# Transposes of x as its tiles are scaled, the next block's x inside the last down pass, and a later place for the phase tables

**Profiler page.** How to read it: one execution, slowest core, us unless ns; L and a number is a source line. 1 busy time by engine, 2 the same in 40 slices (tenths; PEclk the granted TensorE clock), 3 DMA queues, 4 the chain that set the end, 5 groups by cost and what they waited for, 6 DMA issues and landing times.

```text
span 2528.0 us, 33477 instructions
## 1 busy us (share of the span) xinstructions
PE 2453.4 (97%) x11642; PEld 2014.3 (80%) x11642; DVE 1733.4 (69%) x2579; ACT 762.2 (30%) x1479; POOL 851.4 (34%) x689
## 2 busy tenths in 40 slices
PE   6999999999999999999989999999999999999997
PEld 5777788888788888878868877888888888887886
DVE  6945355646899999889850244556468888887896
ACT  4125313312333333332231252142123333333222
POOL 2321222360355555533223222224403333334221
PEclk9999999999999999999999999999999999999999
DMA  6233343351244344598522124424411222227873
GB/s 193 90 103 92 113 152 107 114 211 59 92 145 140 130 143 139 189 349 306 189 74 100 55 80 138 138 95 144 181 67 75 76 83 85 81 75 260 312 239 134
DMA packets 154856, 350.58 MB, mean 139 GB/s; under 512 B 20424, under 2 KB 37608, under 8 KB 154744
## 3 DMA queue, kind: packets, MB, share of 16 engines
q1 hardware_dynamic: 116896, 269.28, 31.0%
q10 hardware_dynamic: 37848, 79.80, 9.1%
HBM read 268.82 MB, written 80.21 MB: 138 GB/s over the span
## 4 chain that ended last, share of the span: by engine, by line
PE 89%; DVE 8%; ACT 1%; issue 1%; ACTq 0%; POOL 0%; DVEq 0%; POOLq 0%
PE ps L480 28%; PE ps L482 27%; PE ps L481 27%; PE ps L2136 1%; PE ps L2122 1%; PE ps L2071 1%; PE ps L2060 1%; DVE act_lo L1364 1%; PE ps L2139 1%; PE ps L2137 1%; PE ps L1980 0%; DVE glu_y L1608 0%; DVE ybr_lo L1613 0%; PE ps L2051 0%; PE ps L1959 0%
## 5 line engine op out<-in xcount | busy, mean ns | idle before, releaser
L480 PE MATMUL ps<-act_hi,w_hi 128*128 128x512 f32 x832 | 334.1, 402 | 12.7 <-DVE act_lo L1364 7.1
L785 POOL CAST slot_hi<-pair_raw 128x512 fp32r<-128x512 f32 x220 | 201.9, 926 | 393.2 <-PE ps L482 306.4
L742 POOL CAST w_hi<-w_raw 128x1024 fp32r<-128x1024 f32 x72 | 78.2, 1086 | 741.9 <-PE ps L482 727.9
L482 PE MATMUL ps<-act_hi,w_lo 128*128 128x512 f32 x832 | 327.7, 394 | 0.0
L481 PE MATMUL ps<-act_lo,w_hi 128*128 128x512 f32 x832 | 326.7, 393 | 0.0
L480 PE MATMUL ps<-act_hi,slot_hi 128*128 128x512 f32 x704 | 274.3, 390 | 1.7 <-DVE pre L1726 1.4
L481 PE MATMUL ps<-act_lo,slot_hi 128*128 128x512 f32 x704 | 273.9, 389 | 0.0
L482 PE MATMUL ps<-act_hi,slot_lo 128*128 128x512 f32 x704 | 273.9, 389 | 0.0
L480 PE MATMUL ps<-act_hi 128*128 128x512 f32 x616 | 240.8, 391 | 5.6 <-DVE act_lo L1775 5.6
L481 PE MATMUL ps<-act_lo,act_hi 128*128 128x512 f32 x616 | 240.3, 390 | 0.0
L482 PE MATMUL ps<-act_hi,act_lo 128*128 128x512 f32 x616 | 240.2, 390 | 0.0
(11 more groups left out here) (335 smaller groups left out, 5036.0 us busy)
## 6 DMA issues: line engine op xcount, KB each, us to landing
w_raw<-in_wu SPq DMA_DIRECT2D x88, 512.0 KB, 3.4
pair_raw<-in_wu SPq DMA_DIRECT2D x88, 512.0 KB, 4.1
step_f<-ff SPq DMA_DIRECT2D x88, 512.0 KB, 5.3
ff<-z SPq DMA_DIRECT2D x44, 512.0 KB, 2.6
gates<-junk ACTq DMA_DIRECT2D x64, 256.0 KB, 2.0
sig<-gates ACTq DMA_DIRECT2D x32, 512.0 KB, 5.5
tbl_o<-tables ACTq DMA_DIRECT2D x32, 384.0 KB, 3.4
step_w<-in_wu SPq DMA_DIRECT2D x22, 512.0 KB, 6.5
```

Source lines behind the costliest of these rows:

```text
L480: nc.tensor.matmul(out, lh, rh, start=first, stop=False, skip_group_check=onto)
L482: return nc.tensor.matmul(out, ll, rh, start=False, stop=last, skip_group_check=onto)
L742: nc.gpsimd.tensor_copy(hi, w_raw[b][:, :]).then_inc(hi_made, 1)
L785: nc.gpsimd.tensor_copy(slot_hi[j][:, :, :], src).then_inc(slot_half[KIND[j]], 1)
```

**Timings so far.**

| what | value |
|---|---|
| median of runs | 2524.95 us |
| profiled execution, its span | 2529.75 us, 2528.0 us |
| TensorE matmuls, busy | 2453.4 us, 97% of the span |
| VectorE, ScalarE, GpSimd busy | 69%, 30%, 34% |
| chain that ended last | TensorE 89%, VectorE 8%, ScalarE 1% |
| 20 to 40 us: matmuls busy, granted clock | 17.21 us, 0.91 |
| 40 to 60 us: the same | 17.40 us, 0.91 |
| 130 to 140 us: the same | 6.05 us, 0.66 |
| 1280 to 1290 us, 1290 to 1300 us: the same | 6.83 us, 0.97; 8.03 us, 0.86 |
| 1310 to 1320 us: the same | 8.02 us, 0.83 |
| VectorE on the phase tables, six groups | 5.4 + 5.3 + 4.1 + 4.0 + 3.3 + 3.2 = 25.3 us |
| VectorE busy, 150 to 180 us | 1.17 us |
| VectorE busy, 1240 to 1260 us, 1260 to 1280 us | 10.41 us, 13.58 us |

**Computes.**

```python
h = rms_norm(x, norm_mix)
q, k, v, u, g = split(h @ w_in)                  # 512 | 128 | 128 | 512 | 2 x 1024
branch_a = window_attention(q, k, v, sinks, bias) @ w_attn_branch
branch_b = s5_mixer(u, lam, log_dt, b, c, d, w_glu, b_glu) @ w_ssm_branch   # complex diagonal recurrence
g_a, g_b = split(sigmoid(g))
x = x + (g_a * branch_a + g_b * branch_b) @ w_out
h = rms_norm(x, norm_ffn)
z = causal_dwconv(h @ w_up, conv_w, conv_b)      # width 3, 2 x 2816 channels
val, gate = split(z)
x = x + (gelu(gate) * val) @ w_down
out = rms_norm(x, norm_final)
```

**Modification.**

- Transposes: one wait per scaled tile, and six banks filled tile by tile; two banks follow. Block 1's first half of x is transposed and split in the last down pass, one tile after each of steps 34 to 41. Steps from 33 on keep their operands in the upper columns of `act_hi` and `act_lo`.
- The first two projections wait for each low part in place of all eight, and use other banks. The weights' first low part waits until x is scaled.
- The loads of the recurrence's inputs go from ScalarE's queue to SyncE's, behind x; a small square root runs on ScalarE ahead of the squares of x.
- Phase tables behind the output tables, once the input tables are stored; the first-order products in two parts between projections 17, 18 and 19; gate(0) ahead of the transposes of v.
- Step 1's high and low parts ahead of the last convolution work.

```diff
+        def proj_bank(n):
+            return {1: 0, 2: 1}.get(n, n % 2)
+        def x_bank(blk, h, k):
+            return 4 + k % 4 if blk and h == 0 else (4, 5, 6, 7, 2, 3, 4, 5)[k]
+        def made_at(t, n):
+            late = t - 3 * PAIRS_K
+            return (t % 4, n) if late < 0 else (2 + late // 2 % 2, late % 2)
+        def used_for(t):
+            return t - 2 if t == 3 * PAIRS_K else t - 3
...
@@ gpsimd split
+                if later:
+                    pool.wait_ge(xn_ready, HK)
@@ scalar
-            for o, i in s5_loads:
-                act.dma_start(o, i).then_inc(s5_in, 16)
+            act.wait_ge(chain_p, 1)
+            copy(stat_x["std"][:, HK:], kprev[:, 0:HK], func=ACT.Sqrt)
...
+                        value_hi(1)        # in the last period, behind value_hi(0)
...
+                    if blk + 1 < BLOCKS and t >= X_STEP + 3:
+                        transposed_hi(blk + 1, 0, t - X_STEP - 3, t - X_STEP - 2)
@@ vector
-            norm_x(0, 1)
             dve.wait_ge(s5_in, 16 * N_S5_IN)
             exp_of(s["dt"], ldt[:, :])
+            norm_x(0, 1)
...
-            (the phase tables, then set_dve += 1)
             ... input tables, output tables ...
+            dve.wait_ge(set_out, 16)
+            while n < NCH:
+                some = PAIRS if n * PAIRS <= HALF else HALF // n
+                for a in range(0, PAIRS, some):
+                    ...
+                    cmul(tcs[:, p, 0, n:2 * n], tcs[:, p, 1, n:2 * n], ...)
+                n *= 2
+            dve.sem_inc(set_dve, 1)
...
+                    else:
+                        step_lows(1)       # last period, ahead of near(0), far(0)
...
+                    if blk + 1 < BLOCKS and t >= X_STEP + 3:
+                        transposed_lo(blk + 1, 0, t - X_STEP - 3, t - X_STEP - 2)
@@ tensor
             def transposes(blk, h):
-                    if k == 0:
-                        pe.wait_ge(xn_ready, blk * 8 + 4 * h + 4)
+                if h:
+                    pe.wait_ge(act_ready, blk * 24 + KD)
+                if blk:
+                    pe.wait_ge(dn_evac, blk * ADDS)
+                for q in range(4):
+                    pe.wait_ge(xn_ready, blk * 8 + 4 * h + q + 1)
+                    for k in range(6):
+                        ins = turned(blk, h, k, q)
+                        if q == 3:
+                            ins.then_inc(tr_done, 1)
+                for k in range(6, KD):
+                    ...
+            def next_transposed(blk, k):
+                if k == 0:
+                    pe.wait_ge(xn_ready, blk * 8 + 4)
+                    pe.wait_ge(dn_evac, (blk - 1) * ADDS + 24)
+                if k >= 4:
+                    pe.wait_ge(act_ready, blk * 24 + k - 3)
+                for q in range(4):
+                    ins = turned(blk, 0, k, q)
+                ins.then_inc(tr_done, 1)
...
             def proj(n):
-                    if blk and n < 3:
-                        pe.wait_ge(dn_evac, blk * ADDS)
+                    if blk and n in (0, 2):
+                        pe.wait_ge(dn_evac, blk * ADDS - 3 + n // 2)
+                    for k in range(KD):
+                        if n < 2:
+                            pe.wait_ge(act_ready, blk * 24 + 8 * n + k + 1)
+                        ins = three(...)
...
+                gate(0)                    # ahead of the transposes of v
...
+                    if blk == 0 and 17 <= n < 19:
+                        s5_first_order(2 * n - 34, 2 * n - 32)
```

More of the change, by code:

```diff
@@ L60 @@
 CHUNK = 2
+X_STEP = 34
 RAW = 5
@@ L503, in build @@
         t_a, t_b = place(80, ("t_a", [PAIRS * STEP * SC]), ("t_b", [PAIRS * STEP * SC]))
+        t_c, t_d = place(112, ("t_c", [HALF]), ("t_d", [HALF]))
         kmat, = place(80, ("kmat", [PAIRS, 2, P]))
@@ L551, in store_state_output @@
             def store_state_output():
-                sp.wait_ge(set_dve, 5)
+                sp.wait_ge(set_dve, 4)
                 for g in range(2):
@@ L695, in _ @@
                     load(0, 0, 0)
-                    load_x(sp, 0, 2, 4)
+                    load_x(sp, 0, 2, 3)
                     load(0, 1, 1)
+                    load_x(sp, 0, 3, 4)
+                    for o, i in s5_loads:
+                        sp.dma_start(o, i).then_inc(s5_in, 16)
                     for o, i in loads:
@@ L736, in _, with split @@
             nc.gpsimd.memset(carry[:, :, :], 0.0).then_inc(chain_p, 1)
-            def split(n_slot, n_all, b, hi, lo):
+            def split(n_slot, n_all, b, hi, lo, later=False):
                 pool.wait_ge(raw_in[b], n_slot * 16 + 16)
@@ L756, in _ @@
                     for b in range(2):
-                        ring(0, 0, b, b)
+                        split(0, b, b, w_hi[b][:, :, :].rearrange("p k n -> p (k n)"),
+                              w_lo[b][:, :, :].rearrange("p k n -> p (k n)"), later=b == 0)
                 else:
@@ L840, in _ @@
                     elif t >= 4:
-                        pool.wait_ge(d_used, blk * STEPS + t - 3)
+                        pool.wait_ge(d_used, blk * STEPS + used_for(t))
                     pool.wait_ge(step_in[t % RAW], loads_by(blk, t))
                     for n in range(products(t)):
-                        nc.gpsimd.tensor_copy(d_hi[t % 4][n], weight_of(t, n)).then_inc(d_half, 1)
+                        slot, part = made_at(t, n)
+                        nc.gpsimd.tensor_copy(d_hi[slot][part], weight_of(t, n)).then_inc(d_half, 1)
                     if blk == 0 and t == 2:
@@ L868, in bias_and_angles, with angles @@
                 act.dma_start(A["bias_scr"], bc(natb[0:QH, :].unsqueeze(1), [QH, CH, NREL])).then_inc(bias_st, 16)
+            def angles():
                 act.wait_ge(set_dve, 2)
@@ L890, in store_phases @@
             def store_phases():
-                act.wait_ge(set_dve, 3)
+                act.wait_ge(set_dve, 5)
                 act.dma_start(A["tables"][:, :, TB_C:TB_T].rearrange("g p n -> p g n"),
@@ L903, in state_input, with first_order @@
                               wt[:, :, :, :].rearrange("p a b n -> p a (b n)")).then_inc(set_out, 16)
-            def first_order():
-                for j in range(4):
+            def first_order(lo, hi):
+                for j in range(lo, hi):
                     act.wait_ge(set_pe, 9 + j + 1)
@@ L921, in root, with transposed_hi @@
                 copy(stat["std"][:, lo:hi], stat["var"][:, lo:hi], std, 1, func=ACT.Sqrt)
-            def transposed_hi(blk, h):
-                for n in range(8 * h, 8 * h + 8):
+            def transposed_hi(blk, h, lo=0, hi=KD):
+                for n in range(8 * h + lo, 8 * h + hi):
                     k = n % 8
                     act.wait_ge(tr_done, blk * 16 + n + 1)
-                    copy(act_hi[:, k, h * HALF:(h + 1) * HALF], ps[:, 4 + n % 4, :], hi_done, 1, scale=gain[:, k:k + 1])
+                    copy(act_hi[:, k, h * HALF:(h + 1) * HALF], ps[:, x_bank(blk, h, k), :], hi_done, 1, scale=gain[:, k:k + 1])
             def x_squares(blk, lo, hi):
@@ L965, in proj_out @@
                     act.wait_ge(*((s_used, blk * U_OUT + proj_unit(n) + 1) if h else (proj_done, blk * N_IN + u + 1)))
-                    src = ps[:, h, :].rearrange("p (a q) -> p a q", q=CH) if u < 4 else ps[:, h, :]
+                    out = ps[:, proj_bank(n), :]
+                    src = out.rearrange("p (a q) -> p a q", q=CH) if u < 4 else out
                     copy(dst, src, proj_evac, 1)
@@ L974, in _ @@
                         transposed_hi(blk, 1)
[L975 to L980, removed]
+                    if n == 1 and blk == 0:
+                        bias_row()
+                        angles()
+                    elif n == 1:
+                        for i in range(4, TT):
+                            out_square(blk - 1, i)
+                        root(stat_o, var_o, std_o, out_parts(blk - 1) + 1, 4, 8)
                     if blk and 4 <= n < TT:
@@ L1016, in _ @@
                     state_input()
-                    proj_out(14)
-                    act.wait_ge(set_dve, 5)
+                    for n in range(14, 17):
+                        proj_out(n)
+                    act.wait_ge(set_dve, 4)
                 copy(v_even[CH:, 0, :], vprev[CH:, :])
@@ L1028, in _ @@
                 copy(vprev[CH:, :], v_even[CH:, TT, :], kv_ready, 1)
-                for n in range(15 if blk == 0 else 12, 20):
+                for n in range(17 if blk == 0 else 12, 20):
                     proj_out(n)
-                if blk == 0:
-                    first_order()
+                    if blk == 0 and n < 19:
+                        first_order(2 * n - 34, 2 * n - 32)
+                    elif blk == 0:
+                        store_phases()
                 def attn_out_hi(i):
@@ L1236, in value_hi @@
                     else:
-                        act.wait_ge(d_used, blk * STEPS + t - 3)
+                        act.wait_ge(d_used, blk * STEPS + used_for(t))
```

(92 more changed lines are left out.)

12 lines of the change are left out of this document (2 added, 10 removed).

**Forecast.** TensorE, busy 97% of the span, was taken to bound the kernel. Savings of 9 + 7 + 4 + 8 = 28 us, less 3 us for new small waits, gave 2500 us, range 2489 to 2512 us.

**Effect.** The edit saved 1.4% of the run time.

The changed kernel takes 2490.31 us (median of 4 runs, 2489.93 to 2492.09) against 2526.39 us on the same chips (4 runs, 2524.25 to 2529.0). The ratio is 0.9858, with a 95% interval of 0.9841 to 0.9875: 36 us faster. The profiled execution has a span of 2490.3 us, 37.7 us less than the 2528.0 us before.

The account below looks back on a forecast made before the run.

Parts of the forecast that it names:

- the 4 us counted for the down stage: Start of the down stage: of TensorE's 5.6 us in two waits for step 1's low parts, 4 us saved.
- Opening: Kernel start: first projection near 19.5 us, not 26.13; pacing saves some 4 us in the second half; together about 9 us.
- products at half clock would give part of the gain back: First projection in the opening: products at half clock return part of the earlier start; no separate size given.
- Phase tables and what lies beside them: Set-up: tables moved behind input tables save 5 us; interleaved first-order products and projection bank swap save a further 2 us.
- Boundary: Between blocks: first projection about 1287 us, 3 us net after moved transposes; second half's low parts and clock about 5 more.
- new waits in the last pass: Last pass: 3 us taken off for small waits, as VectorE gets eight more tiles and operands have fewer places.

**Why the forecast held, and which of its steps did not.**

The forecast was 2500 us, faster by 25 to 27 us, in a range of 2489 to 2512; measured were 2490.31 us, 36 us faster (2526.39 before on the same chips). The direction held and the time lies 1.3 us inside the lower end of the range. The steps underneath missed in both directions, and that it stayed inside is partly luck: had the 4 us counted for the down stage come as well, the time would have been some 2486 us, outside.

**The main cause.** The kernel is faster because TensorE, which sets its time and has the same 11642 matmuls, no longer waits for whole operands and tables, and no longer runs at half clock behind such waits: 37.7 us of the profiled span, of which 13.9 us are busy time (2453.4 to 2439.5 us, the same instructions at a granted clock of 0.997 in place of 0.992) and the rest waits. Two parts of the change carry most of it. With the first projections waiting for all eight low parts again, in place of following each one, the kernel took 2506.4 us: 14.3 us of span, as 10.2 us of waits in three places and 5.5 us of slower matmuls, less 2.1 us of a later wait that shrank. With the phase tables ahead of the input tables again it took 2504.2 us, 12.4 us of span, by one stop of 11.2 us. With both undone it took 2518.4 us, 25.3 us of span, so about two thirds of the gain are these two, and they add up.

**Opening: forecast 9 us, measured 13.4.** Lead is here how much earlier TensorE reaches a place than before the change. The first product was placed near 19.5 us and came at 20.53 (26.13 before), and the second half's transposes have a lead of 8.5 us. By the transposes of v the lead is 15.3 us (9.9 us on the clock of the trace, and 5.4 us for a gate product that now comes ahead of them), of which 1.9 belong to a stop of ScalarE, below. The step that failed is that products at half clock would give part of the gain back. There was nothing to give back, and the half clock of the old opening was itself gained: the clock was 1.00 from the first product on, where before it stood at 0.56 from 26.1 to 30.0 us (10 matmuls in 3.9 us) and at 0.54 from 46.7 to 50.0 us (8 in 3.3 us), each time behind a wait for low parts. At 0.23 us each those 18 would take 4.1 us in place of 7.2, so by estimate 3 of the 4.4 us that the forecast lacked are clock. In the new kernel the products followed their low parts one by one and ran at the faster of the two levels, 2.4 GHz. Waits of 2.0 and 1.6 us in the old opening, and three of 3.4 us with the low parts waited for again, were followed by half speed. The length of a wait alone does not tell: one of 1.9 us at 94.9 us of the old kernel, behind steady projections, was followed by matmuls at 0.23 us. One piece of half speed is left in both kernels, and their granted clock does not show it (1.00): the first 24 transposes take 5.3 us, 0.22 us each, though nothing holds them up, and the same transposes of the second half take 0.11 us each (19 in 2.09 us). The Trainium skill's page TensorE: Matmul & The Clock Gate, section HAM oscillation — how this bites in real kernels, describes such a return to half speed behind waits for DMA; the windows here, 0.56 and 0.54, agree, behind waits for VectorE. The loads moved to another queue and the early square root were part of this term; without them the kernel took 2492.4 us, with a delay of 1.7 us in the opening that the measured times do not tell from nothing.

**Phase tables and what lies beside them: forecast 7 us, measured 13.5.** The forecast took the wait at the input tables, 4.3 us, and its clock. Between the transposes of v and the last transpose of the input tables the lead grew by 7.2 us, and three more pieces belonged to the same chain. First, ScalarE's in-order store: before, it idled 11.4 us for the phase tables and TensorE 1.9 us for ScalarE. Second, 1.3 us up to the first attention product, about the 1.2 us that TensorE had waited for a copy of the first-order products. Third, 3.1 us behind it, where TensorE had run at a clock of 0.61 and 0.53 from 186 to 194 us and now runs at 1.00. The windows of 60 to 200 us show the sum of it (length, then busy time and instructions of TensorE, weight loads, VectorE, ScalarE and GpSimd, then granted clock, DMA share and GB/s), first before the change, then after:

```profile
60.00:200.00 140.00, 131.16 (x681) 108.52 (x680) 91.33 (x164) 27.47 (x53) 41.51 (x20) 0.95 0.36 96
```

```profile
60.00:200.00 140.00, 140.00 (x810) 115.04 (x810) 106.90 (x189) 41.45 (x112) 45.39 (x22) 1.00 0.40 110
```

TensorE is now busy in all of it, 810 matmuls in place of 681. The forecast also read the wait as it stood in the old timetable. With TensorE earlier, the same tables would have cost more: put back ahead of the input tables, they stopped it for 11.2 us, and with their store moved out of ScalarE's way for 16.1 us, so that the kernel took 2509.6 us (2504.2 with the store where it was). VectorE's chain was longer than the work beside it, whichever engine showed the wait.

**Down stage, step 1 ahead of the convolution: forecast 4 us, measured 0.** The step that failed is that step 1's operands, made ahead of the last convolution work, would end TensorE's wait. The lead is 26.9 us ahead of this stage and 26.7 at its first products. The two waits for low parts, one in each block, were 5.6 us and are 5.3. Step 1's parts are early now, the convolution work lies behind them, and TensorE waits 3.8 us for step 2's where it waited 3.9 for step 1's. The forecast counted a wait as saved because its cause was moved ahead, and did not follow VectorE to the next thing that TensorE needs. This is read from the two traces; the order alone was not run.

**Boundary: forecast 8 us, less 3 for new waits in the last pass; measured 10.8 to the end of the kernel.** The moved transposes cost 3.5 us as forecast. The first product comes 1.5 us behind the last down matmul and not 3, since VectorE's bank add that it waits for starts at 1262.09 us, 0.7 us behind that matmul. The forecast had no term for what this rests on. The add stands behind four scalings of output tiles, which took 7.79 us before, with GpSimd's subtraction for a weight's low part beside them, and 4.87 us after, with nothing beside them. With 7.79 us the add would start 2.9 us later, an estimate, and most of what this term measured above its forecast would be gone. The second half gave 5.5 us more by the last attention product of the block. The small waits that were subtracted never came: TensorE is busy for all of 1225 to 1255 us and does not wait up to the last down matmul. Where the transposes stand is the lesser part: with them behind the pass again, still paced, the kernel took 2494.0 us, 2.9 us of span, and in that run the four scalings again had GpSimd's subtraction beside them and took some 7.8 us, so not even the 2.9 us are the place alone.

The terms that were too small (opening 4, tables 6, boundary 3, and 3 us taken off for waits that never came) outweigh the 4 us for step 1 that did not come. Still open is how the remaining 8 us or so divide (37.7 less 25.3, 2.9 and 1.3): the start of the transposes with the first scaled tile (some 2 us in the opening), the projection banks, the divided first-order products and the gate product moved ahead were not run alone.

**What to carry to other kernels.**

Let the consumer follow each piece of its operand, not the whole: a wait removed in front of the bounding engine is worth its length and about half as much again where that engine's clock falls behind it (10.2 and 5.5 us here, for three waits of 3.4 us; behind another of 1.9 us it did not fall). When one part of a change brings the bounding engine forward, price every other chain in the new timetable, as a wait of a few us can become one of 16. Before a wait is counted as saved, follow the engine that caused it to its next delivery: the same work in another order may only name another step. And look at what runs beside an engine that others wait for: four scalings on VectorE were 2.9 us longer where GpSimd's subtraction ran beside them.

**What the runs showed that was not expected.**

- The first-order products ahead of attention were followed by a clock of 0.61 and 0.53 for 8 us; no single wait there was longer than 1.2 us. With those products placed between projections the clock is 1.00 in the same stretch.
- Four scalings of output tiles on VectorE took 7.79 us in the kernel before (from 1277.92 us, one of them 3.42 us) and 4.87 us after (from 1257.31 us, 1.28 us each), with the same shapes. Beside the slow one runs GpSimd's subtraction of a weight's high part (3.25 us from 1278.98 us); beside those after the change GpSimd has nothing. With the next x transposed behind the pass the pair is back, 3.42 us beside 3.25. The same pairing lengthened the set-up: with the phase tables ahead, a copy of 128x16 took 2.27 us beside such a subtraction and the next one 0.18 us. The traces show the two together each time; no run moved the subtraction alone.
- Two large costs in one stretch added up (14.3 and 12.4 us alone, 25.3 together) although a wait seemed able to hide the other delay, since the chain of VectorE that makes the tables starts behind data that TensorE hands it.
